# Set-up of the taps, the convolution's layer norm and the transpositions of short blocks rearranged in a streaming-encoder layer

## The edit

Three parts. In the set-up the barrier goes; the taps are still reordered by 32 matmuls, now into two other PSUM banks, and ScalarE copies them within the first sequence's input norm; conv_b and the norm's two vectors come by twelve DMAs of single elements instead of by matmuls; VectorE makes the masks inside its input-norm loop; the scratch tiles lie elsewhere. In attention, slots of at most 512 keys write both heads' differences into one tile, block by block in turn, and one DMA transposes them. In the convolution norm VectorE alternates one subtraction and one product (six groups behind) where it did four and four; ScalarE evicts the first three z tiles before its loop and reaches the later ones three groups earlier; TensorE puts channels back after the fourth z tile of a chunk and not after the third; an activation ahead of the statistics loads the square root's table.

```diff
--- before.py
+++ after.py
@@ -40,7 +40,8 @@
 NTAU = S // NPH
 LAG_W = 2
 NWC = 4
-LAG_P = 8
+LAG_P = 6
+LAG_A = 5
 NVP = 8
 NSZ = 4
 NTN = 7
@@ -52,6 +53,7 @@
 LAG_PV = 3
 PV_KEYS = 2400
 WBCAP = 6144
+MERGE_KEYS = 512
 NWT = 8
 SLOTS = [(c, qb) for c in range(NCH) for qb in range(NB)]
 NSL = len(SLOTS)
@@ -97,9 +99,14 @@
 
...
+MERGED = [slot_len(n) <= MERGE_KEYS for n in range(NSL)]
+WB_ITEM = [(n, hh) for n in range(NSL) for hh in ((0,) if MERGED[n] else (0, 1))]
+WB_OFF, WB_DEP = ring([slot_len(n) * (2 if MERGED[n] else 1) for n, hh in WB_ITEM], WBCAP)
+WB_AT = {it: i for i, it in enumerate(WB_ITEM)}
+WT_ITEM = [(u, hh) for u in range(NSUP) for hh in ((0,) if MERGED[2 * u] else (0, 1))]
+WT_SIZE = [slot_len(2 * u) * (4 if MERGED[2 * u] else 2) for u, hh in WT_ITEM]
 WT_OFF, WT_DEP = ring(WT_SIZE, WTCAP)
+WT_AT = {it: i for i, it in enumerate(WT_ITEM)}
 
 
 def slot_tiles():
@@ -275,15 +282,19 @@
         vrev3 = R1[:, :].rearrange("p (b f) -> p b f", b=NB)
         pT3 = U[:, 0:2 * NCH * S].rearrange("p (c t) -> p c t", c=NCH)
         wT = [R2[:, o:o + z].rearrange("p (k q) -> p k q", q=256) for o, z in zip(WT_OFF, WT_SIZE)]
+
...
         ws3 = [w.rearrange("p (k n) -> p k n", k=NCH) for w in ws]
         wP3 = wP[:, :].rearrange("p (g j) -> p g j", g=NG)
 
-        io1 = uview(45568, 128, F32)
-        cwrow = uview(36864, 1024, F32)
-        cvrow = uview(40960, 1024, F32)
-        ident32 = uview(45056, 128, F32)
-        cwrep = uview(0, NG * 128, F32)
-        cvrep = uview(16384, NG * 128, F32)
+        cwrep = uview(51200, NG * 128, F32)
+        cwrow = uview(67584, 1024, F32)
+        ident32 = uview(71680, 128, F32)
+        io1 = uview(72192, 128, F32)
         xts = [uview(i * 4096, 1024, F32) for i in range(NXT)]
...
-        wb = [uview(65536 + 2 * WB_OFF[i], slot_len(i // 2), BF16) for i in range(2 * NSL)]
+        wb = [uview(65536 + 2 * WB_OFF[i], slot_len(n) * (2 if MERGED[n] else 1), BF16) for i, (n, hh) in enumerate(WB_ITEM)]
...
         def wt_wait(e, g, hh):
-            e.wait_ge(s_wT[g % NWT][hh], 16 * (g // NWT + 1))
+            if hh == 0:
+                e.wait_ge(s_wT[g % NWT][0], 16 * (g // NWT + 1))
+            elif not MERGED[g % NSL]:
+                e.wait_ge(s_wT[g % NWT][1], 16 * sum(1 for m in range(g % NWT, g + 1, NWT) if not MERGED[m % NSL]))
...
         def sp_prog(e):
             e.dma_start(out=cwrow[0:31, :], in_=conv_w).then_inc(s_cwld, 16)
-            for i, v in enumerate((conv_b, cln_g, cln_b)):
-                e.dma_start(out=cvrow[i:i + 1, :], in_=v.rearrange("(o n) -> o n", o=1)).then_inc(s_cvld, 16)
-            barrier(e, 1)
             for s in range(NSEQ):
-                bk = 1 + 5 * s
+                bk = 5 * s
                 e.dma_start(out=g_in, in_=ln_in_g.partition_broadcast(128)).then_inc(s_gb, 16)
                 e.dma_start(out=b_in, in_=ln_in_b.partition_broadcast(128)).then_inc(s_gb, 16)
...
@@ -460,15 +472,17 @@
                     g = s * NSL + n
                     nblk = NB - SLOTS[n][1]
                     i = g % 2
-                    for hh in range(2):
-                        e.wait_ge(s_sub, 2 * g + hh + 1)
-                        j = 2 * (n // 2) + hh
-                        if g >= NWT:
-                            wt_wait(e, g - NWT, hh)
+                    if g >= NWT:
+                        wt_wait(e, g - NWT, 0)
+                        wt_wait(e, g - NWT, 1)
+                    for hh in ((0,) if MERGED[n] else (0, 1)):
+                        m = 2 if MERGED[n] else 1
+                        e.wait_ge(s_sub, 2 * g + hh + m)
+                        j = WT_AT[n // 2, hh]
                         if WT_DEP[j] is not None:
-                            e.wait_ge(s_pv, s * NSUP + WT_DEP[j] // 2 + 1)
-                        e.dma_start(out=wT[j][:, i:i + nblk, i * 128:(i + 1) * 128],
-                                    in_=wb[2 * n + hh], transpose=True).then_inc(s_wT[g % NWT][hh], 16)
+                            e.wait_ge(s_pv, s * NSUP + WT_ITEM[WT_DEP[j]][0] + 1)
+                        e.dma_start(out=wT[j][:, m * i:m * (i + nblk), i * 128:(i + 1) * 128],
+                                    in_=wb[WB_AT[n, hh]], transpose=True).then_inc(s_wT[g % NWT][hh], 16)
                 barrier(e, bk + 2)
...
             v_load(e)
-            barrier(e, 1)
             for s in range(NSEQ):
-                bk = 1 + 5 * s
...
                     for hh in range(2):
                         e.wait_ge(s_scan, 2 * g + hh + 1)
-                        d = WB_DEP[2 * n + hh]
-                        if d is not None:
-                            wt_wait(e, s * NSL + d // 2, d % 2)
-                        e.tensor_tensor(out=wb[2 * n + hh], in0=PiX[n][:, hh, 0:L],
-                                        in1=PiX[n][:, hh, 1:L + 1], op=ALU.subtract).then_inc(s_sub, 1)
+                        if MERGED[n]:
+                            it = WB_AT[n, 0]
+                            dst = wb[it].rearrange("p (b h k) -> p b h k", h=2, k=128)[:, :, hh, :]
+                            src = [PiX[n][:, hh, o:o + L].rearrange("p (b k) -> p b k", k=128) for o in (0, 1)]
+                        else:
+                            it = WB_AT[n, hh]
+                            dst = wb[it]
+                            src = [PiX[n][:, hh, o:o + L] for o in (0, 1)]
+                        if WB_DEP[it] is not None:
+                            dn, dh = WB_ITEM[WB_DEP[it]]
+                            wt_wait(e, s * NSL + dn, dh)
+                        e.tensor_tensor(out=dst, in0=src[0], in1=src[1], op=ALU.subtract).then_inc(s_sub, 1)
...
         def pe_prog(e):
             e.wait_ge(s_ident, 2)
-            e.wait_ge(s_rep, 2)
+            e.wait_ge(s_rep, 1)
             for g in range(NG):
-                ins = e.matmul(out=lg[0][:, g * 32: g * 32 + 31], lhsT=cwrep[0:31, g * 128:(g + 1) * 128],
+                ins = e.matmul(out=po[g // 16][:, g % 16 * 32: g % 16 * 32 + 31], lhsT=cwrep[0:31, g * 128:(g + 1) * 128],
                                rhs=rev_free(ident32[0:31, 0:31]), start=True, stop=True)
             ins.then_inc(s_cwps, 1)
-            for g in range(NG):
-                ins = e.matmul(out=po[1][:, g * 4: g * 4 + 3], lhsT=cvrep[0:3, g * 128:(g + 1) * 128],
-                               rhs=ident32[0:3, 0:3], start=True, stop=True)
-            ins.then_inc(s_cwps, 1)
-            barrier(e, 1)
...
+                            if tb == 0 and s == 0:
+                                e.wait_ge(s_wpc, 4)
...
-                                               rhs=wT[2 * u + hh][:, j, 0:nq],
+                                               rhs=wt_view(u, hh)[:, j, 0:nq],
...
                     if j >= 3:
                         bank_wait(e, (s, "zz") + PAIRS[j - 3])
                     pe_gemm(e, (s, "zz", c, t4), PZ[j % 3], wz, hT3, t4)
-                    if t4 == 2:
+                    if t4 == 3:
                         e.wait_ge(s_z2, s * NG + 4 * c + 4)
                         if c >= 1:
                             e.wait_ge(s_z5, s * 32 + 4 * c)
...
         def act_prog(e):
-            barrier(e, 1)
...
                 e.wait_ge(s_const, 2)
                 for k in range(NB + 6):
+                    if s == 0 and k == 4:
+                        e.wait_ge(s_cwps, 1)
+                        for a in range(NPH):
+                            for h in range(2):
+                                ins = e.activation(out=wP3[32 * a:32 * (a + 1), 16 * h:16 * (h + 1), NPH - 1 - a:NPH - 1 - a + 31],
+                                                   in_=po[h][32 * a:32 * (a + 1), :].rearrange("p (g j) -> p g j", g=16)[:, :, 0:31],
+                                                   func=AF.Copy)
+                            ins.then_inc(s_wpc, 1)
+                    if s == 0 and k == 8:
+                        for i, v in enumerate((conv_b, cln_g, cln_b)):
+                            for a in range(NPH):
+                                e.dma_start(out=cvec[32 * a:32 * (a + 1), i * NG:(i + 1) * NG],
+                                            in_=v.rearrange("(g c) -> c g", g=NG), allow_slow_non_contiguous=True).then_inc(s_cvld, 16)
...
+                        if s == 0 and c == 0:
+                            e.wait_ge(s_cvld, 16 * 12)
...
                 barrier(e, bk + 3)
 
+                e.activation(out=rsF[:, 0:1], in_=epsb[:, :], func=AF.Sqrt)
                 e.wait_ge(s_sum, 2 * s + 1)
                 e.activation(out=rstdP, in_=pmean, func=AF.Square).then_inc(s_m2, 1)
                 e.wait_ge(s_var, s + 1)
                 e.activation(out=rstdP, in_=rstdP, func=AF.Sqrt, bias=epsb[:, :], scale=1.0).then_inc(s_vsq, 1)
-                for k in range(NG + LAG_P):
+                for i in range(3):
+                    c, t4 = PAIRS[i]
+                    e.wait_ge(s_acc, ACC[s, "zz", c, t4])
```

(104 more changed lines are left out.)

## What the kernel has to compute

```
D_MODEL = 1024; BATCH = 16; SEQ = 2048; DEPTH = 1
SB_HEADS = 16; SB_HEAD_DIM = 64; CV_KERNEL = 31
...
def _stick_breaking_attention(q, k, v):
    # A[t,s] = sigmoid(l_ts) * prod_{s<j<t} (1 - sigmoid(l_tj)), l_ts = q_t.k_s / sqrt(Dh), s < t
    ...
def _hybrid_layer(x, ...):
    h = x @ w_in
    q, k, v, z_sb, c_val, c_gate, z_cv, g_sb, g_cv = jnp.split(h, SPLIT_POINTS, axis=-1)
    o_sb = _stick_breaking_attention(to_heads(q), to_heads(k), to_heads(v)).reshape(bsz, seq, SB_WIDTH)
    y_sb = (o_sb * jax.nn.silu(z_sb)) @ w_sb_proj
    u = c_val * jax.nn.sigmoid(c_gate)
    u = _causal_depthwise_conv(u, conv_w, conv_b)          # 31 taps
    u = jax.nn.silu(_layer_norm(u, conv_ln_g, conv_ln_b))
    y_cv = (u * jax.nn.silu(z_cv)) @ w_cv_proj
    merged = jax.nn.sigmoid(g_sb) * y_sb + jax.nn.sigmoid(g_cv) * y_cv
    return _layer_norm(DEEPNORM_ALPHA * x + merged @ w_out, ln_g, ln_b)

def reference(x, ...):
    h = _layer_norm(x, ln_in_g, ln_in_b)
    for l in range(DEPTH):
        h = _hybrid_layer(h, ...)
    return h
```

## Where the time went without the edit

| What | Value |
|---|---|
| time, median of 3 runs | 2618.1 us (2617.12 to 2702.11) |
| the profiled execution's own time | 2612.79 us |
| its span, slowest core | 2611.3 us |
| spans of the 8 cores | 2580.7 to 2611.3 us |
| mean granted TensorE clock of the cores | 0.899 to 0.907 |
| TensorE busy | 2012.0 us (77%) |
| VectorE busy | 1883.6 us (72%) |
| GpSimd busy | 1835.7 us (70%) |
| ScalarE busy | 1202.1 us (46%) |
| share of TensorE in the chain that ended last | 53% |
| share of DMA in it | 12% |

### Its profile

The page is one execution under the profiler, slowest core; times in us unless marked ns, Lnnn a source line. Parts: engine busy times, 40 slices in busy tenths (PEclk is TensorE's granted clock), DMA queues, the critical chain, the costliest instruction groups (busy, mean ns, idle before and its releaser), DMA issues.

```text
span 2611.3 us, 40347 instructions; the slowest of 8 cores (2580.7 to 2611.3 us)
## 1 busy us (share of the span) xinstructions
PE 2012.0 (77%) x11768; PEld 949.0 (36%) x11976; DVE 1883.6 (72%) x1342; ACT 1202.1 (46%) x1709; POOL 1835.7 (70%) x1383
## 2 busy tenths in 40 slices
PE   4986777767775997779939776777677769967996
PEld 4433333333333443334414333333333334422442
DVE  3658988888887553538873888988798855534588
ACT  0755555546564233512236665566555523344122
POOL 1548987878887476637843788888788847664577
PEclk9989888889888999989969888889888889979998
DMA  5649897898797363465564679877988755444563
GB/s 110 118 69 150 148 141 129 142 152 128 128 155 149 65 109 68 89 174 156 162 184 78 113 133 165 148 134 127 148 148 141 153 99 93 90 77 75 188 193 120
DMA packets 752441, 336.28 MB, mean 129 GB/s; under 512 B 678980, under 2 KB 711748, under 8 KB 752230
## 3 DMA queue, kind: packets, MB, share of 16 engines
q1 hardware_dynamic: 608998, 249.78, 44.7%
q0 software_dynamic: 124800, 50.34, 17.4%
q10 hardware_dynamic: 18432, 33.56, 4.3%
HBM read 182.59 MB, written 58.72 MB: 92 GB/s over the span
## 4 chain that ended last, share of the span: by engine, by line
PE 53%; DMA 12%; issue 11%; ACT 7%; DVE 6%; POOL 5%; SPq 3%; POOLq 2%; DVEq 0%; ACTq 0%
PE po L640 15%; PE lg L640 11%; DMA R<-U 10%; PE lg L818 4%; PE po L683 4%; PE po L749 4%; DVE U L1066 3%; ACT U L911 3%; POOL U L572 3%; PE po L835 3%; PE lg L713 3%; SPq L470 3%; PE lg L779 2%; PE po L779 2%; POOLq L402 2%
## 5 line engine op out<-in xcount | busy, mean ns | idle before, releaser
L1066 DVE TENSOR_TENSOR_SCAN U<-U,po 128x1536 f32<-128x1536 f32 (+15 forms) x512 | 1189.8, 2398 | 200.1 <-ACT U L911 200.0
L572 POOL TENSOR_TENSOR U<-U 128x1536 bf16<-128x1536 f32 (+15 forms) x512 | 1016.1, 1999 | 178.8 <-DVE U L1066 142.1
L911 ACT ACTIVATE U<-lg 128x1024 f32<-128x1024 f32 (+3 forms) x640 | 544.7, 900 | 37.5 <-PE lg L719 21.7
L640 PE MATMUL po<-hT,wsA 128*128 128x512 bf16 x2102 | 537.2, 406 | 31.1 <-ACT sg L976 12.5
L749 PE MATMUL po<-R 128*64 128x256 bf16 (+1 forms) x2304 | 179.0, 311 | 221.4 <-DMA R<-U 201.9
L713 PE MATMUL lg<-U 64*128 64x512 bf16 (+3 forms) x1280 | 225.1, 376 | 137.2 <-ACT U L911 134.3
L640 PEld LDWEIGHTS po<-hT,wsA 128*128 128x128 bf16 x2176 | 211.3, 103 | 302.7 <-issue 106.5
L640 PE MATMUL po<-hT,U 128*128 128x512 bf16 x970 | 254.1, 408 | 9.8 <-issue 9.3
L749 PEld LDWEIGHTS po<-R 128*64 128x64 bf16 x2304 | 147.5, 127 | 249.2 <-issue 247.5
L640 PE MATMUL lg<-hT,wsA 128*128 128x512 bf16 x876 | 202.4, 386 | 9.9 <-POOL U L578 6.8
L626 POOL TENSOR_TENSOR hT<-U 128x512 bf16<-128x512 f32 x64 | 107.7, 1684 | 122.0 <-DVE U L1126 112.0
(11 more groups left out here) (110 smaller groups left out, 2523.4 us busy)
## 6 DMA issues: line engine op xcount, KB each, us to landing
U<-x SPq DMA_DIRECT2D x64, 512.0 KB, 7.6
U<-gates SPq DMA_DIRECT2D x64, 512.0 KB, 3.9
wsA<-w_in POOLq DMA_DIRECT2D x96, 256.0 KB, 6.4
gates<-sg ACTq DMA_DIRECT2D x64, 256.0 KB, 3.5
gates<-R ACTq DMA_DIRECT2D x64, 256.0 KB, 3.4
y<-U SPq DMA_DIRECT2D x32, 512.0 KB, 5.4
U<-w_in POOLq DMA_DIRECT2D x8, 1024.0 KB, 11.8
R<-U SPq DMA_TRANSPOSE x512, 4.1
```

The lines of the kernel that those rows point to most:

```text
L572: e.tensor_tensor(out=wb[2 * n + hh], in0=PiX[n][:, hh, 0:L], in1=PiX[n][:, hh, 1:L + 1], op=ALU.subtract).then_inc(s_sub, 1)
L640: ins = e.matmul(out=acc, lhsT=wt[:, kc, :], rhs=rhs3[:, kc, t4 * 512:(t4 + 1) * 512], start=(kc == 0), stop=(kc == NCH - 1))
L911: e.activation(out=PiX[n][:, :, 1 + p_ * 512: 1 + p_ * 512 + m], in_=lg[nqk % 2][:, :].rearrange("p (h k) -> p h k", h=2)[:, :, 0:m], func ...
L1066: e.tensor_tensor_scan(out=PiX[n][:, hh, 1:L + 1], data0=PiX[n][:, hh, 1:L + 1], data1=zb, initial=1.0, op0=ALU.mult, op1=ALU.max).then_in ...
```

## On the chip

The kernel now needs 2.7% less time.

The changed kernel took 0.973 of the time of the kernel before (95% interval 0.969 to 0.978): about 2550 us against about 2620. Its profiled execution took 2548.26 us against 2612.79, so 64.5 us less. (The median over all its executions, 2589.56 us, holds disturbed ones that the comparison leaves out.)

What follows compares the result with a forecast made beforehand. Three stages, each bound by something else: gains of 28 (set-up), 22 (convolution norm, then bound by TensorE) and 8 us (attention) sum to 58, from 2618 to 2560 us, range 2532 to 2592.

Steps and rivals of the forecast that it cites:

- 28 us for the set-up: Set-up: without barrier and vector matmuls, value weights load at 38 to 42 us, not 69.5; gain 28 us, once.
- 22 for the convolution norm: Convolution norm: most of TensorE's some 14 us of waiting goes; gain 11 us in each of two sequences.
- 8 for attention: Attention: sharing a transposition between heads gains 4 us in each sequence, 8 in all; called the least certain term.
- alternation and early evictions together remove most of it: Convolution norm: both should remove most of TensorE's some 14 us of waiting, after which TensorE bounds the loop.
- two table loads leaving the path: Convolution norm: two table loads leave the path, within the gain of 11 us a sequence; no size of their own.
- The wait behind the last tile: Convolution norm's end: the 18.05 us wait while GpSimd's w_out loads finish stays and only moves earlier.
- pay for the denser stage: Convolution norm: TensorE's clock may give back some gain, since the denser stage starts at 0.93; no size in us.
- may cost a little: Set-up: twelve scattered reads of conv_b and norm vectors, and VectorE's masks, may cost a little of the gain; no size.
- the 38 to 42 forecast: Set-up: estimated time in us before the value projection, in place of 69.5.
- the size taken for the saved transpositions: Attention: saving 4 of 32 transpositions per pair of heads, only where scans are short, was taken as 4 us a sequence.
- The rival that the shared transposition holds up the weighted sum: Attention: over 4 us lost at all sixteen chunk ends, with scattered reads stalling x loads: 2630 us; slower had chance 0.02.

## Looking back

### Why the sum came out right and two of its terms did not

The forecast was 2560 us, faster by over 2%; about 2550 was measured (ratio 0.973). Its sum was 28 us for the set-up, 22 for the convolution norm and 8 for attention, 58 in all. As means over the cores the profiles show 16.3, 22.0 and 24.6, and nothing elsewhere, 62.9 in all. One term was too large by 12 us and one too small by 17: the total was near because two errors cancelled, and that was luck.

**The main cause of the measured gain** is waiting taken out of two loops, 22.0 and 24.6 us. In the convolution norm it is above all ScalarE's earlier evictions of the z tiles: put back to where they were, with all else changed, the stage takes 98.5 and 98.2 us, as before (97.6 and 98.7), and not 87.2 and 87.1. In attention it is, for 10 to 17 of the 24.6 us, the shared transposition: with one for each head again the stage takes 703.0 and 697.5 us and not 694.8 and 688.8. The third part is the set-up, 16.3 us, where a barrier and 13.8 us of matmuls went away.

**Convolution norm: size right, reason half wrong.** The forecast said that TensorE waits some 14 us for late evictions and for products made in blocks of four, and that alternation and early evictions together remove most of it, 11 us a sequence; 10.4 and 11.6 were measured. But alternation has no part in it. With the products in fours again the stage took 86.5 and 87.0 us. The wait was a matter of three PSUM banks. A timeline of the kernel before, between two regroupings (L802, the matmuls that put channels back in order), shows it; L968 is the silu of a group, L976 an eviction, L1113 a product and L640 the z tiles:

```profile
1094.06 0.43 PE L802 MATMUL lg<-U,identb 32*32 32x512 bf16 x16
1094.11 0.81 ACT L968 ACTIVATE U<-U,cvec 128x512 bf16<-128x512 f32 x1 [3.02 <-POOL U L606]
...
1094.83 0.58 ACT L976 ACTIVATE sg<-po 128x512 f32<-128x512 f32 x1
...
1095.50 0.69 DVE L1113 TENSOR_TENSOR U<-lg,sg 128x512 bf16<-128x512 f32 x1 [1.24 <-ACT sg L976]
...
1095.55 1.89 PE L640 MATMUL po<-hT,wsA 128*128 128x512 bf16 x8 [1.06 <-ACT sg L976]
...
1102.99 0.43 PE L802 MATMUL lg<-U,identb 32*32 32x512 bf16 x16
```

TensorE makes three z tiles, then needs one evicted, and ScalarE, which works in order, did that eviction behind the silu of a later group, whose input comes from VectorE and GpSimd. VectorE's products in turn waited for the evictions. Evicting each tile three groups earlier cut that tie, and four groups went from 8.94 us (this timeline) to 7.38, in which TensorE is busy without a gap (30.00 of the 30 us from 1036 to 1066 us of the changed kernel). VectorE's blocks looked guilty because their products waited too; they waited for the same evictions, on the profiled core 23.9 of the 31.8 us that VectorE stood ahead of products in the first sequence. With evictions late, alternation and the later regrouping together shorten the four groups only from 8.94 to 8.58 us, and with evictions early alternation changes nothing. Whether the three evictions ahead of the loop or the shorter lag behind them does more was not tried.

The 11 us a sequence fall into three pieces, as means of both sequences over the cores. The loop from the first to the last regrouping fell from 61.5 to 54.1 us: the evictions. From the last regrouping to the next stage it takes 16.5 us and not 18.7: TensorE regroups after the fourth tile of a chunk (four channel groups) and has done one tile more by then; with the regrouping back after the third tile and the products in fours the stage took 89.4 us, where the granted clock did not fall to 0.81. And the first regrouping starts 1.3 us sooner, at 16.6 us: the square root's table, 1.28 us, is loaded ahead of the statistics. The forecast had counted on two table loads leaving the path; the silu's load, still 1.28 us, shortened nothing, since with it back in its old place the silu of the fourth group still started 15.7 us into the stage. The wait behind the last tile, while the w_out loads finish, stayed as forecast (18.05 us before, 18.40 changed), and the granted clock did not pay for the denser stage (0.93 before, 0.94 after).

**Set-up: 28 us forecast, 16.3 measured.** The step that failed is the one that said the twelve scattered reads of single elements "may cost a little". The first value weights came at 35.9 us, 33.6 us sooner and better than the 38 to 42 forecast. Then ScalarE spent 13.74 us issuing the twelve DMAs in the middle of the loop in which it normalises, and TensorE stood 10.95 us and came back at a granted clock of 0.51, which made its first block about 1.4 us longer. With the same DMAs issued by SyncE behind its x loads, set-up and first input norm take 100.7 us in place of 115.5 and 131.8 before: 31.1 us gained, the forecast and a little more. Neither the masks in VectorE's loop nor the traffic of the reads accounts for it, as both were still there. Whether the whole kernel gains those 15 us was not resolved: that kernel's ratio was 0.974 (0.968 to 0.981), and on the six cores of its profile whose granted clock never fell to 0.81 the mean span was 8.9 us shorter than the changed kernel's.

The Trainium skill, page "DMA: Bandwidth & Descriptors", section "Issuing engines are not separate DMA queues", says that issuing from several engines saves only the sequencer's time to initiate a DMA, which it calls "usually small relative to the DMA itself". This case is outside that "usually": an issue of scattered elements held its engine for 1.1 us and more (4.21 us for four) where such a DMA landed 3.3 to 5.1 us after its issue (median), and whose time that is decides 15 us of the stage.

**Attention: 8 us forecast, 24.6 measured.** The failing step is the size taken for the saved transpositions: 4 us a sequence, beside their number (4 of 32 in each pair of heads) and the bytes, which stay, and without a price for an issue. What a transposition costs in slots of at most 512 keys is its issue: mostly 1.1 to 1.3 us of SyncE, against scans that take 5.8 us for all eight heads of the last four slots. SyncE thus fell further behind in each slot, until the last one's transpositions were issued 6.6 us after their data was ready (mean of all cores; with sharing 1.8). Timeline of the end of attention before (PE L749 is the weighted sum; SPq row: eleven issues without a pause):

```profile
825.04 15.03 SPq L470 DMA_TRANSPOSE R<-U  x11
825.69 5.77 DVE L1066 TENSOR_TENSOR_SCAN U<-U,po 128x512 f32<-128x512 f32 x8
...
831.56 1.89 POOL L572 TENSOR_TENSOR U<-U 128x256 bf16<-128x256 f32 x4
...
835.96 0.96 PE L749 MATMUL po<-R 128*64 128x256 bf16 x8 [3.87 <-DMA R<-U]
...
841.34 0.53 PE L749 MATMUL po<-R 128*64 128x256 bf16 x4 [4.42 <-DMA R<-U]
```

and changed:

```profile
789.81 13.50 SPq L484 DMA_TRANSPOSE R<-U  x9
...
799.16 1.89 POOL L593 TENSOR_TENSOR U<-U 128x256 bf16<-128x256 f32 x4
...
802.18 0.96 PE L766 MATMUL po<-R 128*64 128x256 bf16 x8 [1.77 <-DMA R<-U]
...
804.57 0.53 PE L766 MATMUL po<-R 128*64 128x256 bf16 x4 [1.43 <-DMA R<-U]
```

Before, the subtractions end at 833.45 us and SyncE goes on issuing until 840.07; changed, they end at 801.05 and it is done at 803.31. At the stage end this is bare time: 13.0 us from the last scan to the next stage became 8.6, the clearest part of the gain. At the seven other ends of a pair of heads in a sequence long scans follow. The idle time between scans was 70.6 and 64.6 us, without sharing 74.0 and 68.7, but in another kernel with the changed one's attention 74.3 and 67.5, so this part of the gain is not resolved. The wait list could not tell this: it names DMA for TensorE's wait, since the landing came last, and TensorE's total wait for it (93.8 us, then 94.7) did not even fall.

What stays open is the rest of attention's gain, 7.7 us and perhaps more, nearly all in the second sequence, which the kernel without sharing kept. That kernel still has the other order of waits on SyncE and the other set-up; neither was tried alone, and attention in one sequence varies by some 4 us between profiles of kernels whose attention is the same. With sharing only in the slots of 256 and 128 keys the time from the last scan to the next stage fell to 11.3 and 10.7 us, but the stage was as long as without sharing (700.1 and 699.1 us on four cores, against 700.6 and 699.0). The rival that the shared transposition holds up the weighted sum did not come true: a shared one in the short slots lands 2.9 to 3.3 us after its issue, a single one 2.8 to 3.0.

### What to carry to other kernels

Cost a DMA twice: once on the DMA engines and once as time of the engine that issues it; where small DMAs come faster than about 1.2 us apart, or stand in the loop of an engine that others wait for, the second cost is the one on the path. Where an in-order engine frees buffers for another, look at what stands ahead of that release in its program, and move the release ahead of work that waits for a third engine before rearranging anybody else's loop. When a change has several parts in one stage, undo each alone: the part that looks like the main one may do nothing.

### What the runs showed of the hardware that I had not expected

- A DMA of 1024 single elements takes its issuing engine 1.05 to 1.4 us (4.21 to 5.60 us for four), and a transposition of 128 to 512 keys mostly 1.1 to 1.3 us whatever its size. Longer ones hold it for longer: the median was 1.46 us at 1536 keys and about 2 us at 2048, and the longest issue on the profiled core of the changed kernel was 6.09 us.
- A wait of 10.95 us of TensorE was followed by a granted clock of 0.51 for the first 3 us of work behind it, in which the same matmuls took 1.01 us and not 0.61.
- The table loads took 1.28 us each, before and after. The Trainium skill, page "ScalarE: Activation LUTs", section "What ACT_TABLE_LOAD costs", gives about 1283 ns, and the trace agrees. Loaded ahead of the statistics, the square root's table left the path, and the first regrouping came 1.3 us sooner.
